# Last three output pairs of a decoder block as plain products in three token spans

### Which function is being tuned?

```python
def rmsnorm(x, w):
    xf = x.astype(jnp.float32)
    y = xf * lax.rsqrt(jnp.mean(xf * xf, axis=-1, keepdims=True) + NORM_EPS)
    return (y * w.astype(jnp.float32)).astype(x.dtype)

h = rmsnorm(x, norm_w[l])
proj = jnp.einsum('bsd,de->bse', h, w_in[l])
...
br = jnp.einsum('bsnc,ncd->bsnd', ys, w_branch[l])
gates = jax.nn.sigmoid(g_logit.reshape(b, s, N_BRANCHES, d) + gate_b[l])
merged = jnp.sum(gates * br, axis=2)
x = x + jnp.einsum('bsd,de->bse', merged, w_out[l])
...
return rmsnorm(x, final_norm_w)          # D_MODEL = 4096
```

### Which lines change?

The last three output pairs (13, 14, 15) are no longer Strassen groups. They are made as plain products from the raw merged tiles and the unchanged weights, in three spans of tokens: 512, 256 and 256. A span runs over all three pairs; then its squares are summed, its root and reciprocal taken, and all 16 pairs of that span are multiplied and stored. For this

- the raw tiles M7 and M6 are kept: ScalarE's DMA queue stores them in DRAM in the branch stage, VectorE makes the two differences that overwrite them later, after that store has landed, and GpSimd's queue loads them back over M1 and M5 at the end;
- the weights of the three pairs are staged as bf16 in DRAM early on, and GpSimd's queue loads them and reads the stored pairs back by spans;
- ScalarE applies the norm's weight (Copy with a scale) before a pair is stored, so the last products are plain multiplications by the factor, 12 of 16 pairs by VectorE and four (9 to 12) by GpSimd.

```diff
-GROUPS += [("wl", _n) for _n in range(3)] + [("wh", _n) for _n in range(3)] + [("wo", _n) for _n in range(3, 16)]
+GROUPS += [("wl", _n) for _n in range(3)] + [("wh", _n) for _n in range(3)] + [("wo", _n) for _n in range(3, 13)]
 NG = len(GROUPS)
+SPANS = [(0, TH), (TH, TH + TH // 2), (TH + TH // 2, T)]
+LAST_PAIRS = (13, 14, 15)
...
-            t.wait_ge(facc_made, 16 * 4)
-            t.wait_ge(ones_set, 2)
-            t.wait_ge(c22_made, NG)
-            t.wait_ge(c11_made, NG)
-            for th in range(2):
-                ins = t.matmul(ps[th][:, 0:TH], ones, FACC[th], start=True, stop=True)
-            ins.then_inc(pe_fsum, 1)
+            def span_sum(f):
+                lo, hi = SPANS[f]
+                t.wait_ge(facc_made, ITEMS + 6 * (f + 1))
+                t.wait_ge(ones_set, 2)
+                if f < 2:
+                    t.wait_ge(c21_made, NG)
+                    t.wait_ge(c11_made, NG)
+                else:
+                    t.wait_ge(fmean_made, 1)
+                t.matmul(sum_bank(f)[:, 0:hi - lo], ones2, FACCS[f], start=True, stop=True).then_inc(pe_fsum, 1)
+
+            for f in range(3):
+                lo, hi = SPANS[f]
+                for r in range(3):
+                    for ch in range(2):
+                        if f == 0 and r < 2:
+                            t.wait_ge(c22_made, NG - 1)
+                        elif f == 0:
+                            t.wait_ge(c22_made if ch == 0 else d2_made, NG)
+                        else:
+                            t.wait_ge(xn_made, ITEMS + 6 * (f - 1) + 2 * r + ch + 1)
+                        for half in range(2):
+                            if f == 0 and half == 0:
+                                t.wait_ge(w_in[DIRECT_SEM[2 * r + ch]], 16 * (TURNS[DIRECT_SEM[2 * r + ch] // 4] + 2))
+                            if half == 1 and f == 0:
+                                t.wait_ge(a12_in, 16)
+                            if half == 0 and f == 1:
+                                t.wait_ge(a21_in, 16)
+                            w = DW[r][DW_ORDER[2 * ch + half]]
+                            at = (M3, M1)[half] if f == 0 else (M5, M4)[half]
+                            for k in range(16):
+                                ins = t.matmul(dir_bank(f, r, ch)[:, 0:hi - lo], w[:, k * 128:(k + 1) * 128],
+                                               tile(k, at)[:, lo % TH:lo % TH + hi - lo],
+                                               start=half == 0 and k == 0, stop=half == 1 and k == 15)
+                        ins.then_inc(pe_dir, 1)
+                        if (f, r, ch) == (1, 0, 0) or (f, r, ch) == (2, 0, 1):
+                            span_sum(f - 1)
+            span_sum(2)
...
+                    a.wait_ge(xn_squared, 4 * (n + 1))
+                    for ch in range(2):
+                        area = chunk(XR[n % 3], ch)
+                        a.activation(out=area, in_=area, func=AF.Copy, scale=pcol(PC_FNW + n + 16 * ch)).then_inc(
+                            xn_weighted, 1)
+
+            def raw_away(j):
+                m = MERGED[j]
+                src = TILES[:, m] if m in SPLIT else STG[:, :].rearrange("q (t c) -> q t c", t=NT)
+                a.wait_ge(m_raw, 4 * (j + 1))
+                a.dma_start(out=raw_d[:, :, m * TH:(m + 1) * TH].rearrange("i q c -> q i c"),
+                            in_=src[:, M7:M6 + 1:2]).then_inc(raw_out, 16)
...
+                if g >= 1 and GROUPS[g - 1][0] == "br" and BRANCHES[GROUPS[g - 1][1]][0] == 1:
+                    raw_away(merged_at(GROUPS[g - 1][1]))
...
+            for f in range(3):
+                lo, hi = SPANS[f]
+                for r, n in enumerate(LAST_PAIRS):
+                    for ch in range(2):
+                        k = ITEMS + 6 * f + 2 * r + ch
+                        a.wait_ge(xn_made, k + 1)
+                        a.wait_ge(facc_made, k)
+                        a.activation(out=FSQ[:, 0:hi - lo], in_=span(XR[n % 3], f, ch),
+                                     func=AF.Square).then_inc(xn_squared, 1)
+                    a.wait_ge(xn_squared, ITEMS + 6 * f + 2 * r + 2)
+                    for ch in range(2):
+                        area = span(XR[n % 3], f, ch)
+                        a.activation(out=area, in_=area, func=AF.Copy, scale=pcol(PC_FNW + n + 16 * ch)).then_inc(
+                            xn_weighted, 1)
+                a.wait_ge(fmean_made, f + 1)
+                a.activation(out=FROOT[f], in_=FMEAN[f], func=AF.Sqrt).then_inc(frs_root, 1)
...
+            def tile_sums(dst, made):
                 add(dst(M1), dst(M3), dst(M4))
                 add(dst(M5), dst(M3), dst(M7))
-                add(dst(M2), dst(M6), dst(M4))
+                ins = add(dst(M2), dst(M6), dst(M4))
+                if made is not None:
+                    ins.then_inc(made, 1)
+
+            def tile_differences(dst, made):
                 sub(dst(M7), dst(M7), dst(M4))
                 sub(dst(M6), dst(M6), dst(M3)).then_inc(made, 1)
...
                 v.wait_ge(m_raw, 4 * (j + 1))
-                tiles_of(dst, m_tiles)
+                tile_sums(dst, m_kept)
...
+            def third_use(g):
+                kind, n = GROUPS[g]
+                if kind == "br" and BRANCHES[n][0] == 1:
+                    j = merged_at(n)
+                    v.wait_ge(raw_out, 16 * (j + 1))
+                    v.wait_ge(m_kept, j + 1)
+                    tile_differences(merged_tile(BRANCHES[n][1]), m_tiles)
...
+                if g:
+                    third_use(g - 1)
...
-            v.wait_ge(pe_fsum, 1)
-            for th in range(2):
-                v.tensor_scalar(out=FRS[:, th * TH:(th + 1) * TH], in0=ps[th][:, 0:TH], scalar1=1.0 / D, scalar2=EPS,
-                                op0=ALU.mult, op1=ALU.add).then_inc(fmean_made, 1)
-            v.wait_ge(frs_root, 1)
-            for th in range(2):
-                v.reciprocal(out=FRS[:, th * TH:(th + 1) * TH], in_=FROOT[:, th * TH:(th + 1) * TH]).then_inc(frs_made, 1)
-            v.wait_ge(frs_made, 2)
-            for n in FINAL_ORDER:
-                if n < 13:
-                    v.wait_ge(x_in[n], 32)
+            def span_add(f, r):
+                n = LAST_PAIRS[r]
+                lo, hi = SPANS[f]
+                v.wait_ge(xr_in[n % 3], 16 * (n // 3 + 1))
                 for ch in range(2):
-                    q = chunk(final_area(n), ch)
-                    v.scalar_tensor_tensor(out=q, in0=q, scalar=pcol(PC_FNW + n + 16 * ch), in1=FRS, op0=ALU.mult,
-                                           op1=ALU.mult).then_inc(fin_made, 1)
-
-        FINAL_ORDER = [13, 14, 15] + list(range(13))
-
-        def final_area(n):
-            if n >= 13:
-                return XR[n % 3]
-            if n < 2:
-                return WR[:, 4 * n * 1024:4 * (n + 1) * 1024].bitcast(F32)
-            return BIG[:, (n - 2) * 4 * TH:(n - 1) * 4 * TH]
-
+                    v.wait_ge(pe_dir, 6 * f + 2 * r + ch + 1)
+                    q = span(XR[n % 3], f, ch)
+                    add(q, q, dir_bank(f, r, ch)[:, 0:hi - lo]).then_inc(xn_made, 1)
+                for ch in range(2):
+                    k = ITEMS + 6 * f + 2 * r + ch
+                    v.wait_ge(xn_squared, k + 1)
+                    v.wait_ge(facc_made, k)
+                    add(FACCS[f], FACCS[f], FSQ[:, 0:hi - lo]).then_inc(facc_made, 1)
+
+            def span_mean(f):
+                lo, hi = SPANS[f]
+                v.wait_ge(pe_fsum, f + 1)
+                v.tensor_scalar(out=FMEAN[f], in0=sum_bank(f)[:, 0:hi - lo], scalar1=1.0 / D, scalar2=EPS, op0=ALU.mult,
+                                op1=ALU.add).then_inc(fmean_made, 1)
+
+            def span_rs(f):
+                v.wait_ge(frs_root, f + 1)
+                v.reciprocal(out=FRS[f], in_=FROOT[f]).then_inc(frs_made, 1)
+
+            def span_out(f, pairs):
+                v.wait_ge(frs_made, f + 1)
+                for n in pairs:
+                    if n < 13:
+                        i, count = back_batch(n, f)
+                        v.wait_ge(w_in[i], 16 * (TURNS[i // 4] + count))
+                    else:
+                        v.wait_ge(xn_weighted, 2 * 13 + 6 * f + 2 * (n - 13) + 2)
+                    q = span_pair(n, f)
+                    mul(q, q, FRS[f].unsqueeze(1).broadcast_to(q.shape)).then_inc(fin_made, 1)
+
+            for r in range(3):
+                span_add(0, r)
+            span_mean(0)
+            span_rs(0)
+            span_add(1, 0)
+            span_out(0, FINAL_ORDER[0:4])
+            span_add(1, 1)
+            span_out(0, FINAL_ORDER[4:8])
+            span_add(1, 2)
+            span_out(0, FINAL_ORDER[8:12])
+            span_mean(1)
+            span_add(2, 0)
+            span_rs(1)
+            span_out(1, FINAL_ORDER[0:5])
+            span_add(2, 1)
+            span_out(1, FINAL_ORDER[5:12])
+            span_add(2, 2)
+            span_mean(2)
+            span_rs(2)
```

(194 more changed lines are left out.)

### What does the profiler show before the change?

The page is one execution under the profiler, slowest core; times in us unless marked ns, Lnnn a source line. Parts: engine busy times, 40 slices in busy tenths (PEclk is TensorE's granted clock), DMA queues, the critical chain, the costliest instruction groups (busy, mean ns, idle before and its releaser), DMA issues.

```text
span 2959.6 us, 39315 instructions; the slowest of 8 cores (2953.3 to 2959.6 us)
## 1 busy us (share of the span) xinstructions
PE 2796.4 (94%) x14250; PEld 1281.0 (43%) x14250; DVE 1771.8 (60%) x2356; ACT 483.3 (16%) x707; POOL 332.9 (11%) x632
## 2 busy tenths in 40 slices
PE   0999999999999999999999999999999999999980
PEld 0444444444444444444444444444444443444430
DVE  7854555544564556644544443434789999855556
ACT  4501111111111110111111111111211111211110
POOL 0001111011101111111111100011111111000000
PEclk9999999999999999999999999999999999999995
DMA  9558789797878778898999977757977789788859
GB/s 272 110 93 143 121 123 138 118 143 122 133 122 153 121 124 128 116 142 126 128 166 161 165 132 132 131 123 210 290 222 216 212 235 294 178 174 174 174 137 347
DMA packets 153498, 484.50 MB, mean 164 GB/s; under 512 B 13536, under 2 KB 62048, under 8 KB 136416
## 3 DMA queue, kind: packets, MB, share of 16 engines
q0 software_dynamic: 79168, 283.16, 59.9%
q1 hardware_dynamic: 74144, 198.83, 21.0%
HBM read 628.08 MB, written 136.97 MB: 258 GB/s over the span
## 4 chain that ended last, share of the span: by engine, by line
PE 92%; DVE 3%; DMA 2%; SPq 1%; issue 1%; ACT 0%; DVEq 0%; ACTq 0%
PE ps L376 88%; PE ps L402 2%; DMA BIG<-x 1%; PE ps L467 1%; DVE BIG L637 1%; DVE BIG L1037 1%; SPq L1055 1%; DMA BIG<-gate_hold 1%; PE ps L371 0%; DVE SV L637 0%; SPq L1089 0%; DVE STG L1030 0%; DVE WR L637 0%; DVE SV L971 0%; DVE WR L640 0%
## 5 line engine op out<-in xcount | busy, mean ns | idle before, releaser
L376 PE MATMUL ps<-BIG,WR 128*128 128x512 bf16 x12320 | 2703.4, 379 | 10.7 <-DVE WR L640 7.2
L376 PEld LDWEIGHTS ps<-BIG,WR 128*128 128x128 bf16 x12320 | 1199.3, 98 | 1469.0 <-issue 18.5
L637 DVE TENSOR_TENSOR WR<-WR 128x2048 bf16<-128x2048 bf16 (+1 forms) x396 | 403.3, 1041 | 38.0 <-PE ps L371 38.0
L637 DVE TENSOR_TENSOR BIG<-ps,SV 128x512 f32<-128x512 f32 x292 | 194.6, 687 | 336.6 <-PE ps L376 324.9
L1208 POOL DMA_DIRECT2D WR<-win x300 | 159.0, 532 | 1701.9 <-PE ps L376 1609.7
L640 DVE TENSOR_TENSOR WR<-WR 128x2048 bf16<-128x2048 bf16 (+1 forms) x264 | 274.2, 1039 | 0.0
L371 PE MATMUL ps<-hh,WR 128*128 128x16 bf16 x1536 | 262.1, 171 | 0.0
L605 ACT ACTIVATE SV<-ps 128x512 f32<-128x512 f32 x132 | 78.8, 597 | 1102.8 <-PE ps L376 985.6
L727 DVE TENSOR_TENSOR SV<-SV,ps 128x512 f32<-128x512 f32 x132 | 90.5, 686 | 265.7 <-ACT SV L629 265.5
L637 DVE TENSOR_TENSOR SV<-ps,SV 128x512 f32<-128x512 f32 x216 | 143.8, 687 | 85.6 <-PE ps L376 79.5
L735 DVE TENSOR_TENSOR SV<-SV,ps 128x512 f32<-128x512 f32 x132 | 90.4, 685 | 170.5 <-PE ps L376 170.5
(11 more groups left out here) (84 smaller groups left out, 803.3 us busy)
## 6 DMA issues: line engine op xcount, KB each, us to landing
WR<-win POOLq DMA_DIRECT2D x300, 512.0 KB, 7.1
wbr_half<-wbr POOLq DMA_DIRECT2D x64, 512.0 KB, 12.7
WR<-wbr_half POOLq DMA_DIRECT2D x128, 256.0 KB, 7.4
BIG<-x SPq DMA_DIRECT2D x27, 1024.0 KB, 16.3
gate_hold<-BIG SPq DMA_DIRECT2D x27, 1024.0 KB, 5.8
WR<-wo POOLq DMA_DIRECT2D x52, 512.0 KB, 11.2
BIG<-gate_hold SPq DMA_DIRECT2D x17, 1024.0 KB, 12.1
ys_hold<-STG SPq DMA_DIRECT2D x16, 896.0 KB, 11.9
```

Source lines behind the costliest of these rows:

```text
L376: ins = t.matmul(bank(g, name)[:, 0:TH], w[:, k * 128:(k + 1) * 128], operand(g, m, k), start=fresh and k == 0, stop=k == K - 1, skip_grou ...
L637: return v.tensor_tensor(out=out, in0=in0, in1=in1, op=ALU.add)
```

### What were the times without the change?

| | us |
|---|---|
| median of 3 runs (2960.15 to 3358.13) | 2961.19 |
| the profiled execution's own time | 2961.16 |
| its span, slowest of 8 cores (2953.3 to 2959.6) | 2959.6 |
| TensorE busy in the span | 2796.4 (94%) |
| VectorE busy | 1771.8 (60%) |
| ScalarE busy | 483.3 (16%) |
| GpSimd busy | 332.9 (11%) |
| granted TensorE clock of the slowest core | 0.985 |
| last matmul of the projections ends at | 2875.0 |
| a 256 KB load of branch weights, issue to landing, median | 7.4 |
| the store of a merged pair's seven tiles (896 KB), issue to landing, min / median / max | 13.5 / 17.4 / 26.0 |

### What was predicted before the run?

DMA was taken to bound the kernel's end; earlier result traffic would end it near 2920 us, 39 us earlier, and 9 us of TensorE idleness from the branch-stage wait came on top: 2930 us predicted, between 2907 and 2960.

### What happened to the run time?

Change in run time: +1.2%.

The changed kernel is slower: the ratio of its time to that of the kernel before is 1.0118, with a 95% interval of 1.0074 to 1.0162. The profiled execution took 3008.37 us. The forecast had been 2930 us, at most 2960 us.

What follows compares the result with a forecast made beforehand.

Steps and rivals of the forecast that it cites:

- 7.4 us for the landing: Branch stage: a 256 KB transfer of raw tiles lands in some 7.4 us, more when the queues are full.
- a block of 1 to 3 us a pair: Branch stage: each merged pair blocks VectorE by 1 to 3 us while raw tiles reach memory.
- mostly covered: Branch stage: VectorE's blocks are mostly hidden, less so in the last five groups; 9 us of TensorE idleness in all.
- The 6 us of other work: Branch stage: raw tiles ready at 2279.65 us, VectorE's other work fills the time to about 2286.
- Its way to the other side: Branch stage: the wait isn't covered, 3 us in each of 16 merged pairs add 48 us, giving 2970 us.
- 39 us: Whole kernel: result traffic starting earlier brings the end near 2920 us, 39 us earlier, before the branch-stage wait is counted.
- the tail was to take 117 us: Tail: plain products start at about 2803 us, first store about 2857, 60 us of traffic, end near 2920.
- VectorE and GpSimd had less to do than DMA: Tail: VectorE and GpSimd have less work than the DMA engines, whose 20.2 million bytes make 60 us.
- 54 us had been forecast: Tail: plain products start at about 2803 us, first span complete near 2845, its first store at about 2857 us.
- 340 had been taken: Tail: 20.2 million bytes move at about 340 GB/s, a little under the old rate for shorter pieces, in 60 us.

### Why was the prediction wrong?

The forecast was 2930 us, slightly faster than before; the changed kernel took 2989 to 3008 us, slower than 2961 us.

**The main cause, and the step that failed.** The change makes VectorE wait, in each of 16 merged pairs, until ScalarE's queue has stored two raw tiles (256 KB) in DRAM, before it overwrites them with differences. The forecast saw this wait but took 7.4 us for the landing and a block of 1 to 3 us a pair, mostly covered, 9 us of TensorE idleness in all. It cost about 50 us. That is shown from both sides: with the same bytes stored but of tiles that the differences don't overwrite, so that nobody waits, the changed kernel took 2941.78 us instead of 2993 us (medians); with the store, the later place of the differences and this wait put into the kernel before, it took 3010.64 us instead of 2961.4 us. On core 4, which spans 2979.3 us in the profiled execution, the plain products, which follow the last group, started at 2850.8 us with the wait and at 2801.8 us without.

**Why the term was mis-sized.** Two sizes were wrong. The first is the landing. The forecast took 7.4 us, the median of a load on another queue, at other moments. On core 4 the 16 stores landed after 5.2 to 16.1 us, half of them after 9.6 us or more: those that left within 0.6 us of two 1 MB loads. The second is what VectorE's waiting does to TensorE. The 6 us of other work that VectorE has behind the raw tiles were as forecast, so a landing of 10.2 us left 4.3 us open and one of 16.1 us left 10 us. But "mostly covered" needed slack, and VectorE had been busy for 285 of 300 us before. It stood 54 us for these stores on core 4, in 12 of the 16 pairs. TensorE's waits grew from 8 to 44 us between 2180 and 2560 us, and its granted clock fell from 1.00 to 0.96 there, which is worth some 9 us more by the number of matmuls (1476 for 1685). The forecast had no term for the clock. Its way to the other side, an uncovered wait of 3 us in each of 16 pairs, 48 us in all, had the right mechanism and nearly the right sum; the stated range, which ended at 2960 us, left it out. The 2970 us given for it were still too few, because the new tail gained less than forecast.

**What was right in direction.** Storing the result in spans starts the traffic earlier and gains. With the wait gone the kernel is faster than before by a ratio of 0.9936 (0.9907 to 0.9965), 20 us. The forecast had 39 us. From the start of the plain products to the end the tail was to take 117 us; it took 129.8 us on core 4 (155 us before the change). Of these 13 us, GpSimd's products account for 7 to 8: with all products made by VectorE the kernel took 2934.63 us instead of 2941.78 us, and the tail 122.2 us. The forecast had said that VectorE and GpSimd had less to do than DMA, and had not thought that one slows the other just where the first store waits. That store left 62.1 us after the start of the plain products with GpSimd's help and 56.5 us after it without, and 54 us had been forecast. The remaining 5 us or so are in the rate: over the last 59 to 61 us the DMA engines were fully busy and moved 310 to 314 GB/s, where 340 had been taken and 350 to 357 was seen before. The forecast had lowered the old rate a little for shorter pieces, and no run shows that the pieces are the reason: on core 4 the rate was 279 GB/s from 2870 to 2900 us and 340 GB/s from 2900 to 2931 us, when nearly all that moved were the shortest pieces. Why it is low in the first half is open. So are some 4 us ahead of the tail, where the plain products started at 2801.8 us without the wait and the same work before the change near 2798 us.

**The execution of 3008 us.** The other three took 2989 to 2994 us. In this one, which was profiled, cores 0 and 1 are the slowest, 22 and 27 us longer than core 4. The granted clock of core 0 is 0.81 for most of 2520 to 2680 us, between the two levels of 1.2 and 2.4 GHz, with 78 matmuls in 20 us instead of 94:

```profile
2560.00:2580.00 20.00, 20.00 (x78) 8.31 (x77) 13.92 (x23) 2.39 (x4) 0.17 (x1) 0.81 0.00 1
...
2680.00:2700.00 20.00, 20.00 (x94) 9.09 (x93) 10.98 (x15) 6.27 (x9) 1.59 (x3) 1.00 0.61 125
```

160 us at that pace lose 160 x (1 - 78/94) = 27 us. It comes right behind the stretch with most of TensorE's gaps (62 us busy in 80, from 2440 to 2520 us), but core 4 has the same gaps and was granted 0.98 from 2520 to 2600 us, so whether the gaps brought it on is open. The Trainium skill, in "TensorE: Matmul & The Clock Gate", section "Seeing it yourself", describes a limiter of the peak current that takes a whole die to 81.2% of the full clock. The 0.81 agrees; that it takes the whole die isn't what these rows show, since cores 2 and 3 of the same die had 0.91 and 0.94 from 2520 to 2600 us.

How much of the slow landing the loads beside the store cause is also open. Landings of 9.6 to 16.1 us beside two 1 MB loads and of 5.2 to 8.4 us beside smaller ones point to them, but moving the loads was not tried.

### What carries over to other kernels?

A wait for a transfer inside an engine's program costs the whole time from issue to landing, less the work that engine has left to do behind the issue; take that landing from a transfer on a like queue at that very moment, with its spread. If the engine has next to no idle time, as VectorE here with 285 of 300 us busy, count every microsecond beyond that work. Where a tile is saved only because it will be overwritten, first look whether the result can go elsewhere or the save can be of something that stays; here the same bytes, saved from tiles that stay, cost no wait, though no run makes the right result from such tiles. Before handing part of VectorE's work to GpSimd, ask what VectorE does meanwhile: four of 16 products by GpSimd held up the first store of the result while the DMA engines had little else to move, and giving them back gained 7 us.

### What did the runs show of the hardware that was not expected?

- VectorE slowed down while GpSimd multiplied: a 128x1024 product of VectorE took 1.22 us alone and 3.37 us beside GpSimd's, and an addition of 128x256 took 2.49 us where 0.43 us is usual in the same stage. The Trainium skill, in "SBUF — State Buffer", section "Who interferes with whom", says that only the pair of ports which the two engines share causes contention, that it is an exclusive lock, and that a VectorE instruction with two inputs in SBUF contends with a GpSimd instruction that reads SBUF. The trace agrees: both instructions have two inputs in SBUF, and the 128x1024 product took 2.15 us longer, less than the 2.66 us of one GpSimd product (10.62 us for four).
- A store of 256 KB from ScalarE's queue took 5.2 to 16.1 us from issue to landing in the branch stage (16 stores of core 4), though it is small beside the 1 MB loads, which landed after some 10 us in the median. It took 9.6 us or more whenever two 1 MB loads left within 0.6 us of it.
- The granted clock fell where TensorE had its longest gaps, which makes them cost more than their length: on core 4, from 2440 to 2520 us, it was busy for 61 us and the granted clock was 0.89, where it had been busy for 73 us with 1.00 before the change.
- Matmuls of 256 columns ran at nearly full pace: 176 in 19.38 us, 0.110 us each, hardly more than half of the 0.216 us for 512 columns, so the narrow spans cost TensorE nothing to speak of.
